# Where in SBUF the rows of weights, operands and the MLP's hidden values begin

### What does this kernel compute?

```python
D_MODEL, SEQ, D_FF = 2048, 256, 4 * 2048
...
# first block (IN_PROJ_COLS = 4112 + 3360 columns)
y = _rmsnorm(h, norm_mix[l]) @ w_in[l]
...
h = h + mixed @ w_out[l]
h = h + _cross_attention(_rmsnorm(h, norm_xattn[l]), _rmsnorm(mem, norm_mem[l]),
                         xattn_wq[l], xattn_wk[l], xattn_wv[l], xattn_wo[l])
hn = _rmsnorm(h, norm_mlp[l])
h = h + jnp.square(jax.nn.relu(hn @ mlp_w_up[l])) @ mlp_w_down[l]
...
# second block (8 * 1024 columns)
h = jnp.einsum('bsd,de->bse', x, w_in[layer])
...
out = jnp.einsum('bse,ed->bsd', y, w_out[layer])
x = _layer_norm(DEEPNORM_ALPHA * x + out, ln_gain[layer], ln_bias[layer])
```

### What was edited?

Tiles of weights, `operand` and `mlp_hidden` begin at multiples of 256 bytes. `operand` and the weights' tiles get 16 elements (64 bytes) more, so that the same memory can be seen from its begin or from 64 bytes on. Flipped blocks on `operand` read it from 64 bytes on (`moved`) and their weights from the begin; blocks that move weights over `moved` (V of the cross attention, two column groups of `w_in_2`) have their weights 64 bytes on as well; the other blocks on `operand` (both `w_out`, `xattn_wo`) have both from the begin. `second_operand` begins 64 bytes past a multiple of 256. Tiles behind these have new addresses as well; `h` is one.

```diff
--- before.py
+++ after.py
@@ -332,7 +332,10 @@
     def __init__(self, nc):
         self.nc, self.at, self.top = nc, (nc.sbuf_base + 31) // 32 * 32, 0
 
-    def take(self, name, *shape, dt=F32):
+    def take(self, name, *shape, dt=F32, past=None):
+
+        if past is not None:
+            self.at += (past - self.at) % 256
         size = math.prod(shape[1:]) * (2 if dt == BF16 else 4)
         tile = self.nc.alloc_sbuf_tensor_at(name, list(shape), dt, offset=self.at)
         self.at = (self.at + size + 31) // 32 * 32
@@ -389,12 +392,18 @@
     def tiles(self, room):
         take = room.take
 
+
+
         at = room.at
-        self.raw = [take(f"weights_raw{j}", P, SLOT_K, COLS) for j in range(SLOTS)]
+        raw = [take(f"weights_raw{j}", P, SLOT_K * COLS + 16, past=0) for j in range(SLOTS)]
         room.at = at
-        self.rest = [take(f"weights_rest{j}", P, SLOT_K, COLS, dt=F32R) for j in range(SLOTS)]
-        self.head = [take(f"weights_head{k}", P, HALF_K, COLS, dt=F32R) for k in range(RING)]
-        self.operand = take("operand_head", P, KT, T, dt=F32R), take("operand_rest", P, KT, T, dt=F32R)
+        rest = [take(f"weights_rest{j}", P, SLOT_K * COLS + 16, dt=F32R, past=0) for j in range(SLOTS)]
+        head = [take(f"weights_head{k}", P, HALF_K * COLS + 16, dt=F32R, past=0) for k in range(RING)]
+        both = [take("operand_" + x, P, KT * T + 16, dt=F32R, past=0) for x in ("head", "rest")]
+        place = lambda x, on, n: x[:, on:on + x.shape[1] - 16].rearrange("p (k n) -> p k n", n=n)
+        self.raw, self.rest, self.head = ({on: [place(x, on, COLS) for x in tiles] for on in (0, 16)}
+                                          for tiles in (raw, rest, head))
+        self.operand, self.moved = ([place(x, on, T) for x in both] for on in (0, 16))
         self.cst = take("constants", P, N_CONST)
         self.par = take("parameters", P, 2 * P)
         self.junk = take("junk", P, D, dt=BF16)
@@ -435,7 +444,8 @@
         self.h = take("h", P, NT, D)
         later = room.at
 
-        self.second = take("second_operand_head", P, KT, T, dt=F32R), take("second_operand_rest", P, KT, T, dt=F32R)
+        self.second = (take("second_operand_head", P, KT, T, dt=F32R, past=64),
+                       take("second_operand_rest", P, KT, T, dt=F32R, past=64))
         behind = room.at
         self.xk, self.xv, self.qh = take("xa_k_T", P, KT, T), take("xa_v", P, NT, D), take("xa_head_q_T", P, XD // P, T)
         self.e, self.e_T = take("xa_weights", P, NT, T), take("xa_weights_T", P, NT, T)
@@ -443,7 +453,7 @@
 
         room.at = behind
         self.relu = [take(f"mlp_relu{g}", P, 2, T) for g in range(2)]
-        self.hid = [take("mlp_hidden_" + x, P, KT, T, dt=F32R) for x in ("head", "rest")]
+        self.hid = [take("mlp_hidden_" + x, P, KT, T, dt=F32R, past=0) for x in ("head", "rest")]
 
         self.fin_gain = take("norm_final_rows", P, D)
 
@@ -637,6 +647,7 @@
         for l in range(first, last):
             yield l
             block, slot = BLOCKS[OF_HALF[2 * l]], l % SLOTS
+            raw = self.raw[self.weights_on(OF_HALF[2 * l])][slot]
             part = 2 * l - block.half
             first = block.row + part * HALF_K * P
             rows = slice(first, first + SLOT_K * P)
@@ -646,24 +657,24 @@
             if TABLES_FROM <= l < TABLES_FROM + 2 * AH and l % 2 == 0:
                 self.sync_table((l - TABLES_FROM) // 2)
             if block.cols == COLS:
-                sp.dma_start(self.raw[slot][:, :, :],
+                sp.dma_start(raw[:, :, :],
                              w[rows, block.col:block.col + COLS].rearrange("(k p) n -> p k n", p=P)) \
                     .then_inc(*self.weights_arrived[slot].inc())
                 continue
 
-            sp.dma_start(self.raw[slot][:, :, 0:LORA],
+            sp.dma_start(raw[:, :, 0:LORA],
                          w[rows, LORA_COL:LORA_COL + LORA].rearrange("(k p) n -> p k n", p=P)) \
                 .then_inc(*self.weights_arrived[slot].inc())
-            sp.dma_start(self.raw[slot][:, :, LORA:3 * P],
+            sp.dma_start(raw[:, :, LORA:3 * P],
                          w[rows, 4 * GDN_W:4 * GDN_W + 96].rearrange("(k p) n -> p k n", p=P)) \
                 .then_inc(*self.weights_arrived[slot].inc())
 
     def half_tiles(self, n):
 
-        cols = BLOCKS[OF_HALF[n]].cols
+        cols, on = BLOCKS[OF_HALF[n]].cols, self.weights_on(OF_HALF[n])
         rows = slice(n % 2 * HALF_K, (n % 2 + 1) * HALF_K)
-        return (self.raw[n // 2 % SLOTS][:, rows, 0:cols], self.head[n % RING][:, :, 0:cols],
-                self.rest[n // 2 % SLOTS][:, rows, 0:cols])
+        return (self.raw[on][n // 2 % SLOTS][:, rows, 0:cols], self.head[on][n % RING][:, :, 0:cols],
+                self.rest[on][n // 2 % SLOTS][:, rows, 0:cols])
 
     def scalar_split(self, n):
         if n >= HALVES:
@@ -683,10 +694,16 @@
         self.dve.wait_ge(self.head_made, n + 1)
         self.dve.tensor_tensor(rest, raw, head.bitcast(F32), ALU.subtract).then_inc(self.rest_made, 1)
 
+    def weights_on(self, b):
+
+        return 0 if BLOCKS[b].flip or BLOCKS[b].hidden or self.operand_of(b) is not self.moved else 16
+
     def operand_of(self, b):
         if BLOCKS[b].hidden:
             return self.hid
-        return self.second if B_Q <= b < B_WO or B_MLP <= b < B_IN2 else self.operand
+        if B_Q <= b < B_WO or B_MLP <= b < B_IN2:
+            return self.second
+        return self.operand if B_OUT <= b < B_MLP or b >= B_OUT2 else self.moved
 
     def tensor_block(self, b, needs=None):
 
@@ -825,7 +842,7 @@
             self.act.wait_ge(*self.n_pe.at(f"t{pair}", u))
             for c in range(2):
                 ct = 2 * pair + c
-                i = self.act.activation(self.operand[0][:, ct, :], self.ps[2 + pair % 6][:, c * T:(c + 1) * T], ACT.Copy,
+                i = self.act.activation(self.moved[0][:, ct, :], self.ps[2 + pair % 6][:, c * T:(c + 1) * T], ACT.Copy,
                                         scale=self.pcol(gain, ct))
             i.then_inc(*self.n_act.inc(f"h{pair}", u))
 
@@ -835,7 +852,7 @@
             for c in range(2):
                 ct = 2 * pair + c
                 src = self.ps[2 + pair % 6][:, c * T:(c + 1) * T]
-                out, h = self.operand[1][:, ct, :], self.operand[0][:, ct, :].bitcast(F32)
+                out, h = self.moved[1][:, ct, :], self.moved[0][:, ct, :].bitcast(F32)
                 i = self.dve.scalar_tensor_tensor(out=out, in0=src, scalar=self.pcol(gain, ct), in1=h, op0=ALU.mult,
                                                   op1=ALU.subtract)
             i.then_inc(*self.n_dve.inc(f"r{pair}", u))
@@ -983,7 +1000,7 @@
                 self.act.wait_ge(*self.block_used(B_K))
             for k in range(2):
                 ct = 2 * pair + k
-                i = self.act.activation(self.operand[0][:, ct, :], self.ps[pair % 2][:, k * T:(k + 1) * T], ACT.Copy,
+                i = self.act.activation(self.moved[0][:, ct, :], self.ps[pair % 2][:, k * T:(k + 1) * T], ACT.Copy,
                                         scale=self.pcol("norm_mem", ct))
             i.then_inc(*self.n_act.inc(f"h{pair}", 1))
 
@@ -993,8 +1010,8 @@
             self.dve.wait_ge(*self.n_act.at(f"h{pair}", 1))
             for k in range(2):
                 ct = 2 * pair + k
-                i = self.dve.scalar_tensor_tensor(out=self.operand[1][:, ct, :], in0=self.ps[pair % 2][:, k * T:(k + 1) * T],
-                                                  scalar=self.pcol("norm_mem", ct), in1=self.operand[0][:, ct, :].bitcast(F32),
+                i = self.dve.scalar_tensor_tensor(out=self.moved[1][:, ct, :], in0=self.ps[pair % 2][:, k * T:(k + 1) * T],
+                                                  scalar=self.pcol("norm_mem", ct), in1=self.moved[0][:, ct, :].bitcast(F32),
                                                   op0=ALU.mult, op1=ALU.subtract)
             i.then_inc(*self.n_dve.inc(f"r{pair}", 1))
```

### What did one profiled run look like?

The page is one execution under the profiler, slowest core; times in us unless marked ns, Lnnn a source line. Parts: engine busy times, 40 slices in busy tenths (PEclk is TensorE's granted clock), DMA queues, the critical chain, the costliest instruction groups (busy, mean ns, idle before and its releaser), DMA issues.

```text
span 2404.5 us, 42730 instructions
## 1 busy us (share of the span) xinstructions
PE 2360.4 (98%) x18612; PEld 2116.1 (88%) x18612; DVE 1374.0 (57%) x1985; ACT 1067.1 (44%) x1648; POOL 162.3 (7%) x199
## 2 busy tenths in 40 slices
PE   6999999999999999999999999999999999999998
PEld 6999999978887788998998998998997999989886
DVE  4478776665566455445545445454445556657676
ACT  5444444444444345444443443443444444445452
POOL 0010212111211000000010010000000000000000
PEclk9999999999999999999999999999999999999999
DMA  6545445533443476445655665555555555565653
GB/s 227 177 140 176 144 143 161 168 102 105 145 134 129 142 266 225 143 140 179 224 185 186 191 192 183 188 192 188 184 189 175 184 184 184 177 200 170 179 180 122
DMA packets 233208, 414.77 MB, mean 172 GB/s; under 512 B 28402, under 2 KB 49397, under 8 KB 231861
## 3 DMA queue, kind: packets, MB, share of 16 engines
q1 hardware_dynamic: 213708, 385.39, 50.4%
q10 hardware_dynamic: 19312, 26.65, 3.2%
HBM read 401.43 MB, written 18.44 MB: 175 GB/s over the span
## 4 chain that ended last, share of the span: by engine, by line
PE 94%; DVE 3%; ACT 1%; DMA 1%; issue 1%; SPq 0%; POOL 0%; ACTq 0%; DVEq 0%
PE bank L717 47%; PE bank L720 32%; PE bank L1565 1%; PE bank L1575 1%; PE bank L1572 1%; PE bank L2001 1%; PE bank L2017 1%; PE bank L1892 1%; PE bank L2009 1%; PE bank L1276 1%; PE bank L1908 1%; PE bank L1270 1%; ACT weights_head L677 1%; DMA weights_raw<-in_mlp_w_up_dram 1%; PE bank L1548 1%
## 5 line engine op out<-in xcount | busy, mean ns | idle before, releaser
L684 DVE TENSOR_TENSOR weights_rest<-weights_raw,weights_head 128x1024 fp32r<-128x1024 f32 (+1 forms) x696 | 848.3, 1225 | 692.0 <-ACT weights_head L677 690.8
L677 ACT ACTIVATE weights_head<-weights_raw 128x1024 fp32r<-128x1024 f32 (+1 forms) x696 | 735.2, 1057 | 1017.8 <-PE bank L717 556.3
L717 PE MATMUL bank<-operand_head,weights_head 128*128 128x256 f32 x1968 | 585.4, 297 | 4.2 <-DVE weights_rest L684 2.7
L717 PE MATMUL bank<-operand_rest,weights_head 128*128 128x256 f32 x1968 | 556.8, 283 | 0.0
L717 PE MATMUL bank<-operand_head,weights_rest 128*128 128x256 f32 x1968 | 556.7, 283 | 0.0
L717 PEld LDWEIGHTS bank<-operand_head,weights_head 128*128 128x128 f32 x1968 | 376.7, 191 | 25.5 <-issue 9.9
L717 PEld LDWEIGHTS bank<-operand_rest,weights_head 128*128 128x128 f32 x1968 | 377.4, 192 | 0.6
L717 PEld LDWEIGHTS bank<-operand_head,weights_rest 128*128 128x128 f32 x1968 | 376.8, 191 | 0.0
L717 PE MATMUL bank<-second_operand_head,weights_head 128*128 128x256 f32 x1280 | 359.3, 281 | 0.2 <-DVE second_operand_rest L917 0.2
L717 PE MATMUL bank<-second_operand_rest,weights_head 128*128 128x256 f32 x1280 | 357.3, 279 | 0.0
L717 PE MATMUL bank<-second_operand_head,weights_rest 128*128 128x256 f32 x1280 | 357.1, 279 | 0.0
(11 more groups left out here) (390 smaller groups left out, 2359.8 us busy)
## 6 DMA issues: line engine op xcount, KB each, us to landing
weights_raw<-in_w_in_dram SPq DMA_DIRECT2D x120, 1024.0 KB, 5.3
weights_raw<-in_mlp_w_up_dram SPq DMA_DIRECT2D x64, 1024.0 KB, 5.2
weights_raw<-in_mlp_w_down_dram SPq DMA_DIRECT2D x64, 1024.0 KB, 5.1
weights_raw<-in_w_out_dram SPq DMA_DIRECT2D x32, 1024.0 KB, 5.2
weights_raw<-in_xattn_wk_dram SPq DMA_DIRECT2D x16, 1024.0 KB, 6.3
weights_raw<-in_xattn_wv_dram SPq DMA_DIRECT2D x16, 1024.0 KB, 5.3
weights_raw<-in_xattn_wq_dram SPq DMA_DIRECT2D x16, 1024.0 KB, 5.1
weights_raw<-in_xattn_wo_dram SPq DMA_DIRECT2D x16, 1024.0 KB, 5.1
```

The source lines that it names most:

```text
L677: self.act.activation(head, raw, ACT.Copy).then_inc(self.head_made, 1)
L684: self.dve.tensor_tensor(rest, raw, head.bitcast(F32), ALU.subtract).then_inc(self.rest_made, 1)
L717: m = pe.matmul(bank[:, o:o + T], w[:, k, c * P:(c + 1) * P], x[:, kt, :], **kw)
```

### How long did it take before?

| what | before |
|---|---|
| time, median of 3 runs (lowest to highest) | 2402.47 us (2400.74 to 2403.3) |
| profiled execution, own time / span | 2405.77 us / 2404.5 us |
| PE busy (matmul) | 2360.4 us, 98% |
| PEld busy (weight load) | 2116.1 us, 88% |
| DVE busy / ACT busy | 1374.0 us, 57% / 1067.1 us, 44% |
| PE in the chain that ended last | 94% (line 717 47%, line 720 32%) |
| line 717 matmuls, operand / second_operand | 3 x 1968 / 3 x 1280 |
| line 720 matmuls, operand / mlp_hidden | 3 x 640 / 3 x 512 |
| mean TensorE clock granted | 0.996 of full speed |

### What did the forecast say?

TensorE, busy 98% of the span, was taken to bound the kernel. Hidden values' 10 us plus flipped blocks' 18 to 37 and 0 to 12 made 28 to 59 us, less some woven-chain loss: 2364 us, range 2338 to 2392.

### Did it help?

The kernel now needs 0.74% less time.

| | before | changed |
|---|---|---|
| time, median (6 runs each) | 2402.64 us | 2384.73 us (2383.21 to 2386.43) |
| ratio of the runs | | 0.9926, 95% interval 0.9913 to 0.9939 |
| span of the profiled execution | 2404.5 us | 2383.7 us |

What follows compares the result with a forecast made beforehand.

Steps and rivals of the forecast that it cites:

- TensorE sets the time, and only its pace changes: Whole kernel: TensorE is busy 98% of the span, weight matmuls' pace sets the time; no instruction added, only addresses move.
- The hidden values, 10 us: 1536 matmuls of 512 columns on loaded hidden values fall from 233.1 to about 226.4 ns, saving 10 us.
- a loaded operand off the 64-byte grid costs: Reason for the hidden values' slow matmuls: loaded at byte 160, weights moving at 128, 233.1 ns instead of 226.4.
- The flipped blocks on the first operand, 18 to 37 us: 5904 flipped matmuls get distance 64 bytes: 18 us saved if that does as much as 32 bytes, 37 if twice.
- The forecast's upper case: Flipped blocks: 64 bytes do twice as much as 32, saving 37 us on the first operand and 12 on the second.
- The loss that was forecast in the woven mixers and attention: Some of the flipped gain is lost where woven chains in mixers and attention hold TensorE; no size given.
- The second operand, 0 to 12 us saved: 3840 flipped matmuls save nothing if 64 bytes do as much as 32 bytes, 12 us if twice as much.
- The other blocks of 512 columns, no change: The 1920 other matmuls of line 720 keep their relative place, so no change.
- The strongest way to slower (64 bytes act like the bad pairing): 9744 flipped matmuls at 126.5 ns, as in the hidden values' pairing: 38 + 37 us lost, 10 gained, 2468 us; slower 0.07.

### Why the forecast missed

The kernel was forecast at 2364 us (range 2338 to 2392), 38 us faster; it measured 2384.73 us against 2402.64 us, 17.9 us faster. The time lies in the range and the direction was right, but 20 us of the gain didn't come. Of the 38 us, 10 were forecast for the hidden values, which leaves 28 for the flipped blocks; they gave 11.0 us. Main cause of the gain: two groups of TensorE's weight matmuls start closer together, because the loaded side and the moving side now begin at better places relative to each other. Flipped matmuls on the first operand went from a mean of 119.8 to 117.3 ns from start to start, 13.6 us; those on the hidden values from 233.3 to 226.8 ns, 9.7 us; and flipped matmuls on the second operand gave 2.6 us back. With the flipped blocks' distance (where the moving side begins minus where the loaded side begins) put back to 0 and all else as changed the kernel took 2406.09 us, 21.4 us more, 12.2 us of it on the first operand and 9.0 on the second. With only the hidden values moved to the place of their weights the kernel before fell to 2393.58 us.

**TensorE sets the time, and only its pace changes: right.** PE is busy 98% of the span before and after, and the 20.7 us between the two timelines are all found in the blocks' matmuls.

**The hidden values, 10 us: right in size, with a wrong reason.** Loaded 32 bytes past the moving weights they took 233.3 ns a matmul, at the same place 226.8 ns; 1536 matmuls, 9.7 us. The reason given with it, that a loaded operand off the 64-byte grid costs, was wrong: with both sides 32 bytes past a multiple of 256 the pace stayed at 227 ns, and with the hidden values on the grid but 64 bytes from their weights it was 233.3 ns. The change puts them on the grid and at the place of their weights at once, so the number came out under either reason; that is luck.

**The flipped blocks on the first operand, 18 to 37 us: this term was mis-sized.** They gave 13.6 us, 2.4 ns a matmul where 3.1 to 6.2 were forecast. The step that failed was to read one pair of distances (0 bytes: 120.0 ns, 32 bytes: 116.9 ns) as a slope, by which 64 bytes do at least as much and perhaps twice as much as 32. The pace has no slope: 64 bytes gave 117.8 ns in nearly all stretches, less of a gain than 32 bytes had shown, 96 bytes gave none (120.0 ns) and 128 bytes 118.7 ns. The doubled gain does exist, 113.3 ns at the same distance on the same tiles, but a stretch of matmuls takes it up at its start or not at all, and 8% of the steps had it. The forecast's upper case needed all of them. The loss that was forecast in the woven mixers and attention hardly shows: 5904 matmuls at 2.4 ns would be 14 us.

**The second operand, 0 to 12 us saved: wrong in sign.** It had the better distance already. Moving it from 32 to 64 bytes took its mean step from 116.8 to 117.5 ns and cost 2.6 us over 3840 matmuls. With all flipped blocks at 32 bytes the kernel took 2381.37 us; that this is better than the change is likely, since all its four runs lie below the six of the change, but the two intervals overlap.

**The other blocks of 512 columns, no change: right.** 0.0 us over 24 blocks, though both sides of each moved, from 128 bytes past a multiple of 256 to 64 past one in eight blocks and to a multiple in the others.

**The strongest way to slower (64 bytes act like the bad pairing): did not come.** Flipped blocks have no such bad pairing among the distances tried: at -64, 0, 32, 64, 96 and 128 bytes the slowest pace was the old 120.0 ns.

What decides between the two paces of flipped blocks at 64 bytes, 117.8 and 113.3 ns, is open. It isn't the tile, since both occur on all four tiles that the weights' heads go round. It isn't chance alone, since nine of the 15 fast stretches on the first operand begin at the same matmul in another kernel whose blocks on that operand are the same. Starting each half of the MLP's up blocks with one more matmul of 2 to 256 columns put 3 of 128 halves on the fast pace. The rule inside SBUF or the array that makes the distance count was not found either; no run took the weight loads away.

### What carries over to other kernels?

Where one operand is loaded and the other moved for every matmul and TensorE is the bound, read start-to-start steps by kind of matmul: where kinds of one shape differ by a few ns, look at where the two sides begin in SBUF. Moving weights of 512 columns did best at the very place of the loaded side; 256 moving columns did best a little off it (32 or 64 bytes; 96 gained nothing). Measure each distance in the kernel itself, and don't stretch one good distance into a rule.

### What did the hardware show beyond the forecast?

- The same kind of instruction on the same tiles at the same distance ran at 113.3 or 117.8 ns a step, and a stretch kept what it began with, the fast pace over up to 142 steps. So a mean step can hide two values.
- The distance of the two sides moved the pace by about 3% (120.0 to 116.7 ns, 226.8 to 233.3 ns), and by 6% where the pace of 113.3 ns came with it. The Trainium skill ("SBUF — State Buffer", section "SBUF: two separate sides") says that on the engines' side only the port pair that VectorE and GpSimd share makes contention and that TensorE waits for nobody there. That is about engines against each other; the runs here show that TensorE's own two sides, loaded and moving, are not free of one another's addresses.
- A matmul of 8 columns, with a weight load of its own, cost the stream as much as one of 200: with one such matmul put ahead of each half of 24, the halves start 2.94 us apart in both cases (1157.03 to 1159.97, 1700.41 to 1703.35), against 24 x 117.8 ns = 2.83 us without. The Trainium skill ("TensorE: Matmul & The Clock Gate", section "Back-to-back issue gap") says that in a stream of loads and matmuls both ops set the spacing, which this agrees with; by its formula for the gap alone, N / 2.4 + 2.5 ns, 256 columns would take an estimated 109 ns, and no stretch here was under 113 ns.
